# Filter sines and filter products later in the first stage of a two-layer backbone, and the first gate pair evicted ahead of the third transform part

### Which function is being tuned?

```python
def _hyena_filters(L, f1, fb1, freq, f2, fb2, f3):
    ...
    hid = jnp.sin(freq * (z @ f1.astype(F32) + fb1.astype(F32)))
    hid = jnp.sin(freq * (hid @ f2.astype(F32) + fb2.astype(F32)))
    h = hid @ f3.astype(F32)
    ...
    return h[:, :HY_W] * window, h[:, HY_W:] * window

def _long_conv_bidir(u, h_f, h_b, bias_d):
    ...
    U = jnp.fft.rfft(uf, n=2 * L, axis=1)
    H = jnp.fft.rfft(h_full, n=2 * L, axis=0)
    y = jnp.fft.irfft(U * H[None], n=2 * L, axis=1)[:, :L]
    return y + uf * bias_d.astype(F32)

def _hyena_branch(z, gate, p):
    u = _centred_conv3(z, p["hy_conv_w"], p["hy_conv_b"])
    v, x1, x2 = jnp.split(u, 3, axis=-1)
    ...
    y = x1.astype(F32) * _long_conv_bidir(x2 * v, h_f, h_b, p["hy_bias"])
    return (y * jax.nn.silu(gate.astype(F32))).astype(z.dtype)
```

### What does the change do?

On TensorE the filter products move behind the second pair's last three products, those of the third and fourth windows behind the third pair's first four, the fifth behind the fourth pair's first four, and all transposes behind the fourth pair. On ScalarE each sine moves behind the evictions of its pair, the transposed tiles' evictions behind the fourth pair, and the first gate pair's three evictions ahead of the third transform part; at the attention's end one eviction and one linear step move ahead of the second pair of roots. VectorE's windowings and additions move to match. GpSimd issues the window's load, and the tables' loads behind it, only when the last of the 16 modulation slots has landed.

```diff
@@ -556,6 +556,7 @@
                     return a[bass.ds(l, 1), :, :].rearrange("a p n -> (a p) n")
 
                 pool.dma_start(par[:, :], layer(A["par"])).then_inc(par_in, 16)
+                pool.wait_ge(w_full[(NPRE - 1) % RING], 16 * (NPRE // RING))
                 pool.dma_start(yc[:, :], A["win"][:, :]).then_inc(win_in, 16)
                 def slot_in(name):
                     i = slot_of(l, ("z", name))
@@ -925,23 +926,20 @@
                 pe.wait_ge(hid_ready, 1)
                 wide_mm(6, fw[64:128, 0:64], hid[64:128, :], rows=slice(0, 64)).then_inc(hid_full, 1)
                 first_four(1)
+                last_three(1)
                 pe.wait_ge(hid_ready, 2)
                 filters(0)
                 filters(1)
-                last_three(1)
+                first_four(2)
                 filters(2)
                 filters(3)
-                first_four(2)
+                last_three(2)
+                first_four(3)
                 filters(4)
-                last_three(2)
-                product1(3)
-                product5(3)
+                last_three(3)
                 turn_p(0)
                 turn_p(1)
-                product6(3)
-                product2(3)
                 turn_p(2)
-                last_three(3)
 
 
                 pe.wait_ge(pT_ready, JT - 1)
@@ -1641,7 +1639,6 @@
                         if s == 0:
                             i.then_inc(step.next(), 1)
                     i.then_inc(h_ready, 1)
-                sine(0)
 
                 def lin(name, dst, w1, b):
 
@@ -1656,21 +1653,20 @@
                 for j in range(JT):
                     copied(j, 1)
                     copied(j, 5)
-                    if j == 3:
-                        turned_p(0)
-                        turned_p(1)
                     copied(j, 6)
-                    if j == 1:
-                        sine(1)
-                    if j == 3:
-                        turned_p(2)
+                    if j < 2:
+                        sine(j)
                     if j >= 2:
 
                         act.wait_ge(p_ready, j - 1)
                     lin(f"hv{j}", u_v[j % 2], pcol("cw1", j), pcol("cb", j))
                     lin(f"hx{j}", u_x[j % 2], pcol("cw1", 8 + j), pcol("cb", 8 + j))
+                for j in range(3):
+                    turned_p(j)
                 turned_p(3)
                 for f in range(NF):
+                    if f == 2:
+                        copies(PAIR_HY)
                     act.wait_ge(H_full, f + 1)
                     if f == 0:
                         act.wait_ge(filt_read, NT)
@@ -1687,7 +1683,8 @@
                         A_(hEven, ps[:, 2048:2560], ACT.Copy).then_inc(step.next(), 1)
                         A_(kEven, ps[:, 2560:3072], ACT.Copy).then_inc(H_ready, 1)
                 for j in range(JT):
-                    copies(PAIR_HY + j)
+                    if j >= 1:
+                        copies(PAIR_HY + j)
                     if j == 0:
                         act.wait_ge(p_ready, JT)
                     if j >= 2:
@@ -1819,8 +1816,10 @@
                 copied(PAIR_WL, 6)
                 head_roots(0)
                 lin("wl", tw, dcol("ommu", 12), 0.0)
+                lin("al", tal, dcol("ommu", 13), 0.0)
+                act.wait_ge(oss_full, HEADS)
+                copied(PAIR_R, 1)
                 head_roots(1)
-                lin("al", tal, dcol("ommu", 13), 0.0)
                 act.wait_ge(tw_lin, 1)
                 A_(tw, tw, ACT.Tanh).then_inc(tw_ready, 1)
                 act.wait_ge(root_done, JT + 2)
@@ -1854,7 +1853,8 @@
 
                 for j in range(JT):
                     n = PAIR_R + 2 * j
-                    copied(n, 1)
+                    if j >= 1:
+                        copied(n, 1)
                     copied(n, 5)
                     if j >= 1:
                         squared(j - 1)
@@ -2100,7 +2100,6 @@
                 V.tensor_reduce(dcol("ls", 1), pcol("lq2", 0, 64), AX.X, ADD).then_inc(lam_ready, 1)
 
 
-                sine_args(0)
                 n_lin = [0]
 
                 def taps(name, u, w0, w2):
@@ -2125,24 +2124,25 @@
                     dve.sem_inc(z_free, 1)
 
 
+                sine_args(0)
                 for j in range(JT):
-                    added(j, 2)
-                    if j == 1:
+                    if j == 2:
                         dve.wait_ge(win_in, l * 16 + 16)
                         windowed(0)
                         windowed(1)
+                    added(j, 2)
+                    added(j, 7)
+                    if j == 3:
+                        windowed(4)
+                    added(j, 3)
                     if j == 2:
-                        windowed(4)
-                    added(j, 7)
-                    added(j, 3)
+                        windowed(2)
+                        windowed(3)
                     taps(f"hv{j}", u_v[j % 2], pcol("cw0", j), pcol("cw2", j))
                     taps(f"hx{j}", u_x[j % 2], pcol("cw0", 8 + j), pcol("cw2", 8 + j))
                     TTn(tile(p_in, j), u_v[j % 2], u_x[j % 2], MUL).then_inc(p_ready, 1)
                     if j == 0:
                         sine_args(1)
-                    if j == 1:
-                        windowed(2)
-                        windowed(3)
                 for f in range(2):
                     dve.wait_ge(U_even, f + 1)
                     dve.wait_ge(tab_used, f + 1)
@@ -2172,6 +2172,8 @@
                     do(TTn(yre[:, o], reF, reM, SUB))
                     do(TTn(yim[:, e], imF, imM, SUB))
                     link(TTn(yim[:, o], imF, imM, ADD))
+                added(PAIR_HY, 2)
+                added(PAIR_HY, 7)
                 dve.wait_ge(H_ready, NF)
                 dve.wait_ge(tab_used, NF)
                 Uc, Us_ = ps[:, 3072:3584], ps[:, 3584:4096]
@@ -2183,7 +2185,10 @@
                 link(TTn(yim[:, 4 * S:5 * S], imF, imM, SUB))
                 dve.sem_inc(U_read, 1)
                 for j in range(JT):
-                    all_added(PAIR_HY + j)
+                    if j == 0:
+                        added(PAIR_HY, 3)
+                    else:
+                        all_added(PAIR_HY + j)
                     taps(f"hy{j}", u_v[j % 2], pcol("cw0", 4 + j), pcol("cw2", 4 + j))
                     gate = u_x[j % 2]
                     silu_of(f"hg{j}", gate, gate)
```

### What does the profiler show before the change?

How to read it: one execution, slowest core, us unless ns; L and a number is a source line. 1 busy time by engine, 2 the same in 40 slices (tenths; PEclk the granted TensorE clock), 3 DMA queues, 4 the chain that set the end, 5 groups by cost and what they waited for, 6 DMA issues and landing times. The chain is left out here.

```text
span 2794.9 us, 58600 instructions
## 1 busy us (share of the span) xinstructions
PE 2541.0 (91%) x25144; PEld 1708.5 (61%) x25144; DVE 1185.3 (42%) x2168; ACT 798.9 (29%) x1514; POOL 557.8 (20%) x505
## 2 busy tenths in 40 slices
PE   5889997799899989999969899978998999999999
PEld 2447665467676767666535476645776666666665
DVE  3663335464646363221146534263636363632211
ACT  3122324532424242101021114244433343330110
POOL 1122320121212221112012232201222222221210
PEclk9899998899999999999988999988999999999999
DMA  6111121010101010211531111210110001012121
GB/s 255 31 49 57 57 91 53 23 33 27 34 27 34 27 34 28 106 61 62 189 133 46 41 61 61 86 43 23 33 36 25 30 31 34 27 43 100 66 106 68
DMA packets 41944, 165.64 MB, mean 59 GB/s; under 512 B 5184, under 2 KB 5184, under 8 KB 40160
## 3 DMA queue, kind: packets, MB, share of 16 engines
q1 hardware_dynamic: 35856, 131.09, 13.8%
q0 software_dynamic: 5840, 30.87, 2.8%
HBM read 149.88 MB, written 12.06 MB: 58 GB/s over the span
## 5 line engine op out<-in xcount | busy, mean ns | idle before, releaser
L728 PE MATMUL ps<-scr 32*32 32x32 f32 (+9 forms) x17704 | 676.2, 228 | 89.1 <-issue 31.9
L728 PEld LDWEIGHTS ps<-scr 32*32 32x32 f32 (+5 forms) x17704 | 522.6, 123 | 284.4 <-issue 230.7
L728 PE MATMUL ps<-h,ring 128*128 128x320 f32 x1184 | 368.7, 455 | 21.9 <-ACT h L1640 17.3
L782 PE MATMUL ps<-x,ring 128*128 128x320 f32 x1184 | 363.0, 449 | 6.9 <-DVE scr L2051 5.6
L728 PEld LDWEIGHTS ps<-h,ring 128*128 128x128 f32 x1184 | 227.4, 198 | 124.3 <-issue 35.8
L2051 DVE TENSOR_TENSOR scr<-ps,scr 128x320 f32<-128x320 f32 x174 | 85.4, 491 | 497.2 <-PE ps L728 296.7
L782 PEld LDWEIGHTS ps<-x,ring 128*128 128x128 f32 x1184 | 225.5, 195 | 106.4 <-issue 25.9
L586 POOL TENSOR_TENSOR ring<-ring,sums 128x512 f32<-128x512 f32 x66 | 89.7, 1359 | 769.0 <-PE ps L728 681.0
L782 PE MATMUL ps<-x,sums 128*128 128x320 f32 x592 | 186.8, 459 | 45.9 <-ACT scr L1589 45.9
L1589 ACT ACTIVATE scr<-ps 128x320 f32<-128x320 f32 x174 | 75.2, 436 | 383.7 <-PE ps L728 267.7
L782 PE MATMUL ps<-h,ring 128*128 128x320 f32 x592 | 176.3, 438 | 0.0
(11 more groups left out here) (281 smaller groups left out, 2943.2 us busy)
## 6 DMA issues: line engine op xcount, KB each, us to landing
ring<-in_w SPq DMA_DIRECT2D x240, 512.0 KB, 3.5
spill<-x POOLq DMA_DIRECT2D x8, 640.0 KB, 3.3
scr<-spill POOLq DMA_DIRECT2D x2, 2560.0 KB, 10.2
x<-in_x SPq DMA_DIRECT2D x1, 2560.0 KB, 16.2
yc<-in_win POOLq DMA_DIRECT2D x2, 1280.0 KB, 9.3
x<-in_x POOLq DMA_DIRECT2D x2, 1280.0 KB, 7.7
out_y<-x POOLq DMA_DIRECT2D x8, 320.0 KB, 6.7
x<-out_y POOLq DMA_DIRECT2D x2, 1280.0 KB, 8.0
```

The lines of the kernel that those rows point to most:

```text
L728: return nc.tensor.matmul(out, lhsT, rhs, start=start, stop=stop)
L782: return nc.tensor.matmul(out, lhsT, rhs, start=False, stop=stop, skip_group_check=True)
```

### How long did it take before?

| | before |
|---|---|
| median of three runs | 2795.66 us (2792.83 to 2799.57) |
| the profiled execution, time and span | 2796.73 us, 2794.9 us |
| TensorE busy | 2541.0 us, 91% |
| VectorE busy | 1185.3 us, 42% |
| ScalarE busy | 798.9 us, 29% |
| GpSimd busy | 557.8 us, 20% |
| granted clock of TensorE, mean | 0.955 |
| DMA over the span, mean | 59 GB/s |

### Did it help?

New time over old: 0.9857, so faster.

The changed kernel took 2754.76 us (median of four executions, 2752.01 to 2759.91) where the kernel before took 2794.48 us (median of four): a ratio of 0.9857, 95% interval 0.9836 to 0.9878, or 39.7 us less by the medians. The profiled execution spans 2750.9 us, 44.0 us less than the span before. In all that follows the ratio is not the quotient of the two medians, so a saving read from it can differ from that of the medians by a few microseconds.

What follows compares the result with a forecast made beforehand. TensorE was taken to set the pace, standing still only behind in-order queues of ScalarE and VectorE. Terms of 30 + 13 + 5 + 3 = 51 us, less a few us for new waits, gave 2748 us, range 2732 to 2770.

Steps and rivals of the forecast that it cites:

- The first pair's last product: First stage, first layer: with the sine behind the evictions it can start near 78.7 and not at 88.05, 9.3 us.
- The filter products: First stage: three more products ahead of them hide the 3.93 us wait and the slow matmuls behind it, some 8 us.
- The first stage: Start of each layer: unblocked queues and hidden waits give about 15 us for each layer, 30 us in the sum.
- the 2.5 us taken back: First stage: about 2.5 us deducted because the transposed tiles are evicted only after the last convolution input.
- The gate pair: Third transform part, TensorE's 8.44 us wait: moved evictions give 7 and 6 us; that part's products then bound the inverse transform.
- The attention's end: Attention's last part: an eviction moved ahead of the second pair of roots cuts a 3.9 us wait, 2.5 us a layer.
- The late loads: Kernel start: the 7.34 us wait for weights shrinks by about 3 us when window and tables load later.
- The way to a slower kernel: VectorE: TensorE waits for five windowings and the second range reduction, some 30 us a layer, about 2804 us; slower chance 0.03.
- the few us kept back: Whole kernel: a few us held back from the 51 us sum for new waits.

### Why was the prediction right, and where its terms were off?

The forecast was 2748 us, between 2732 and 2770, and faster; 2754.76 us was measured, 39.7 us less than before where some 48 us were forecast.

The main cause of the measured outcome is one place in ScalarE's queue. The first sine stood ahead of the first pair's evictions and waited for VectorE's range reduction until 77.75 us; TensorE stood 11.42 us for the first of those evictions and came back slower: eight matmuls took 4.01 us instead of 2.32. With nothing changed but that sine's place, behind the evictions, the kernel took 2777.64 us where 2795.96 us was measured before, a ratio of 0.9937 (0.9921 to 0.9954): some 18 of the 40 us. With the whole new order of the first stage alone it took 2777.36 us (0.9928), with the gate pair's evictions alone 2787.78 us (0.9962). The move at the attention's end shortened its stretch by 5.5 and 3.8 us in the traces, but its time alone (0.9984, 0.9963 to 1.0005) does not settle that. The late loads were not run alone.

Point by point:

- The first pair's last product was to start near 78.7 us and not at 88.05, a gain of 9.3 us. It started at 79.22, and that this is so near is chance: the stage began 1.7 us earlier (63.09 against 64.78 us), and VectorE's work ahead of the reduction took 2.1 us longer while GpSimd made two sums of weights that used to come later. From the pair's product 5 to its last product it is 16.13 us and was 23.27: 7.1 us. That the last product would then run slowly after a wait of 5.34 us (3.89 and 4.61 us instead of 2.32) was left out; with it 5.6 us is left in the first layer. That GpSimd's sums are what slowed VectorE was not tested by itself; in all five traces with the sine moved the two groups of VectorE's instructions took 2.77 and 1.23 or 1.24 us, and in the three with the sine in its old place, where the sums come late, 1.70 and 0.17.
- The filter products were to give some 8 us, the wait of 3.93 us and the slow matmuls behind it. Both went, about 10 us together.
- The first stage was to give 15 us a layer and gave 9.0 and 11.4 us. Besides the first pair's term, the step that failed is the 2.5 us taken back for the late eviction of the transposed tiles. It counted the wait and not the clock: the wait was 2.13 and 0.79 us, and the sixteen matmuls behind it took 10.09 and 8.83 us instead of 7.03, together 6.0 and 4.7 us. With the three evictions put ahead of the last two linear steps the sixteen matmuls took 7.13 us and the stage 88.34 and 88.46 us, another 4.6 us less in each layer; that kernel took 2753.03 us in one set of executions and 2747.03 us in a second. The second layer's 11.4 us are partly the traced execution's: before, its stage took 104.45 us in one trace and 102.51 and 101.82 us in two others with the same order, against which the gain is some 9 us.
- The gate pair was to give 7 and 6 us and gave 4.7 and 5.0 us. The forecast had the third transform part bound the inverse transform. The bound lay one step earlier: the pair's last product waited 3.85 and 2.46 us for an addition that stands behind VectorE's second transform part, and then took 4.61 and 3.49 us instead of 2.32.
- The attention's end was to give 2.5 us a layer and gave 5.5 and 3.8 us: 0.95 us was left of the wait of 3.85 us, and the slow product behind that wait, 4.60 us, went with it.
- The late loads were to give 3 us. The wait for weights fell from 7.34 to 4.28 us. The first pair's product 5 began at 62.41 to 63.09 us in the three traces with late loads and at 64.78 to 67.11 us in the five without: about 3 us.
- The way to a slower kernel, TensorE waiting for VectorE's windowings and second reduction for 30 us a layer, did not come about: the whole wait for additions in the first 330 us was 9.2 us, none of it behind a windowing. One windowing did cost something by another way. The fifth stands ahead of the fourth pair's last addition, which began at 139.37 us, 2.0 us after its product had ended; ScalarE's last two linear steps wait for that addition, and the transposed tiles' evictions stand behind them. So the wait of 2.13 us has two causes by the trace, the windowing's place and the evictions' place; only the second was tried.

The terms thus add up to a gain of 20.4 + 9.7 + 9.2 + 1.7 = 41 us by the traces of the two kernels, where the forecast had 51 before it kept a few back. The two traces differ by 44.0 us of span, the medians by 39.7 us. Those 44.0 us hold another 6.0 us in the attention and a loss of 3.1 us behind the second layer's attention, in stretches whose order did not change. The direction and the waits were foreseen for the right reason; that the total came within 7 us of the forecast owes something to luck. The first stage gave 9.6 us, the gate pair 3.3 and the start 1.3 us less than forecast; against that stood 4.2 us more at the attention's end, the few us kept back, and the 2.9 us net from stretches whose order did not change.

### What carries over to other kernels?

Where an engine that works in order serves two chains, look at what each wait at the head of its queue holds up behind it: a half-microsecond eviction behind a sine that waits costs the whole wait, and here moving that one sine behind the evictions gave nearly half of the gain. A short wait of TensorE is to be priced with the slow matmuls that can stand behind it, which here cost from nothing (2.39 us for eight matmuls behind a wait of 3.85 us) to more than the wait itself (10.09 us for sixteen matmuls that take 7.03, behind 2.92 us of waits), so a move that trades a long wait for a short one can give less than the difference of the two. An engine that is set free earlier also meets other work: look at what runs beside it at its new time. And when the same stretches vary by a few microseconds from execution to execution, a part worth 10 us in 2800 needs its trace besides its times.

### What did the runs show of the hardware?

After the same waits (2.13 us, five short transposes, 0.79 us) the same sixteen matmuls took 10.09 us in one layer and 8.83 us in the other. The windows view for the first case, with the granted clock in the third column from the end:

```profile
144.50:154.50 10.00, 9.97 (x17) 4.28 (x18) 1.53 (x3) 0.00 (x0) 0.00 (x0) 0.70 0.00 0
154.50:163.00 8.50, 7.71 (x23) 3.64 (x22) 0.00 (x0) 2.66 (x5) 0.00 (x0) 1.00 0.00 0
```

A mean of 0.70 is part of the stretch at 1.2 GHz and part at 2.4 GHz; behind it the clock is at its upper level. In the kernel before the eight filter products behind the wait of 3.93 us and the products after them ran at a mean of 0.50 from 104 to 116 us, so at the lower level throughout. With the transposed tiles evicted early, where the two waits were 0.36 and 0.79 us, the same sixteen matmuls took 7.13 us at a mean of 1.00.

The price of one and the same wait was not fixed. Behind 3.85 us eight matmuls took 4.61 us in the changed kernel (granted clock 0.50) and 2.39 us with the gate pair alone, in its second layer (granted clock 1.00). The Trainium skill, in TensorE: Matmul & The Clock Gate, section "Part 1: The HAM clock gate", says of the start of a kernel that the number of its slow matmuls varies from run to run. The traces show the like behind a wait inside the kernel: behind the wait of 11.42 us in the first layer, in the same order, the same eight matmuls took 4.01 us in the kernel before, 4.61 us with the gate pair alone and 3.84 us with the attention's end alone. The attention stretches vary too: with the same order they took 341.19 and 341.33 us in the two layers of the kernel with only the first stage changed and 337.55 and 344.14 us with only the first sine moved, and of the last two the longer had TensorE busy for 7.0 us more at a granted clock of 0.93 instead of 0.95.
